# Attention jobs of a two-layer backbone: cached keys and values in a place of their own, prompt jobs between latent jobs in one pipeline of 60

**Profiler page.** How to read it: one execution, slowest core, us unless ns; L and a number is a source line. 1 busy time by engine, 2 the same in 40 slices (tenths; PEclk the granted TensorE clock), 3 DMA queues, 4 the chain that set the end, 5 groups by cost and what they waited for, 6 DMA issues and landing times.

```text
span 3282.0 us, 48326 instructions
## 1 busy us (share of the span) xinstructions
PE 2921.2 (89%) x19932; PEld 2623.6 (80%) x19932; DVE 1786.2 (54%) x2706; ACT 1307.2 (40%) x1918; POOL 337.2 (10%) x335
## 2 busy tenths in 40 slices
PE   7997988898879999969979888988599999999992
PEld 5996878566879899859958785668499899899991
DVE  2242434666642222252524345666488888888886
ACT  2114221354232122121242213542477777777772
POOL 0002121100210000010021211002100000000002
PEclk9996989699989999979969896999799999999996
DMA  5251120100022122232211201001599999999992
GB/s 205 78 186 67 53 104 2 57 1 1 14 90 75 61 90 71 79 140 77 78 68 53 105 1 57 1 1 56 218 351 366 365 357 376 354 359 371 357 367 104
DMA packets 76504, 477.22 MB, mean 145 GB/s; under 512 B 10224, under 2 KB 13808, under 8 KB 26864
## 3 DMA queue, kind: packets, MB, share of 16 engines
q1 hardware_dynamic: 52672, 316.84, 25.9%
q0 software_dynamic: 23616, 157.30, 12.7%
HBM read 455.49 MB, written 27.53 MB: 147 GB/s over the span
## 4 chain that ended last, share of the span: by engine, by line
PE 77%; DVE 9%; ACT 5%; issue 4%; DMA 3%; POOL 1%; SPq 0%; DVEq 0%; ACTq 0%
PE psum L1246 14%; PE psum L1145 10%; PE psum L819 8%; PE psum L1268 7%; PE psum L842 5%; PE psum L1175 4%; PE psum L928 4%; PE psum L1106 3%; PE psum L945 3%; DMA ring<-in_ada 2%; PE psum L1053 2%; PE psum L1011 2%; ACT stage_rounded L1552 2%; PE psum L1038 1%; PE psum L935 1%
## 5 line engine op out<-in xcount | busy, mean ns | idle before, releaser
L1246 PE MATMUL psum<-stage_rounded 128*128 128x256 f32 x3728 | 571.5, 287 | 11.4 <-DVE stage_rounded L1621 4.7
L1246 PEld LDWEIGHTS psum<-stage_rounded 128*128 128x128 f32 x3728 | 512.7, 191 | 28.5 <-DVE stage_rounded L1621 12.1
L1621 DVE TENSOR_TENSOR ring_rounded<-ring,stage_rounded 128x2048 fp32r<-128x2048 f32 (+1 forms) x145 | 319.3, 2216 | 2.4 <-ACT stage_rounded L1552 2.4
L1621 DVE TENSOR_TENSOR stage_rounded<-stage,stage_rounded 128x2048 fp32r<-128x2048 f32 (+1 forms) x144 | 318.0, 2223 | 0.0
L1552 ACT CAST stage_rounded<-ring 128x2048 fp32r<-128x2048 f32 (+1 forms) x145 | 269.2, 1862 | 45.1 <-PE psum L1268 28.9
L1552 ACT CAST stage_rounded<-stage 128x2048 fp32r<-128x2048 f32 (+1 forms) x144 | 268.5, 1869 | 44.9 <-PE psum L1268 28.7
L1268 PE MATMUL psum<-stage_rounded 128*128 128x512 f32 x940 | 251.8, 394 | 0.1
L1447 ACT ACTIVATE stage<-psum,arena 128x640 f32<-128x640 f32 (+1 forms) x180 | 126.4, 706 | 232.1 <-DVE arena L1943 232.1
L1246 PE MATMUL psum<-ring_rounded,stage_rounded 128*128 128x256 f32 x760 | 215.3, 283 | 0.0
L1268 PEld LDWEIGHTS psum<-stage_rounded 128*128 128x128 f32 x940 | 175.1, 188 | 42.9 <-DVE stage_rounded L1621 3.7
L1053 PEld LDWEIGHTS psum<-stage 128*128 128x128 f32 x1008 | 134.1, 203 | 69.6 <-issue 36.0
(11 more groups left out here) (299 smaller groups left out, 6137.9 us busy)
## 6 DMA issues: line engine op xcount, KB each, us to landing
ring<-in_ada SPq DMA_DIRECT2D x48, 1024.0 KB, 4.8
ring<-in_moe_gu SPq DMA_DIRECT2D x48, 1024.0 KB, 7.2
ring<-in_moe_gu POOLq DMA_DIRECT2D x47, 1024.0 KB, 7.8
stage<-in_moe_gu SPq DMA_DIRECT2D x46, 1024.0 KB, 7.9
stage<-in_moe_gu POOLq DMA_DIRECT2D x46, 1024.0 KB, 7.5
ring<-in_unit SPq DMA_DIRECT2D x22, 1024.0 KB, 4.7
stage<-in_moe_down SPq DMA_DIRECT2D x22, 1024.0 KB, 7.9
stage<-in_moe_down POOLq DMA_DIRECT2D x22, 1024.0 KB, 7.8
```

The lines of the kernel that those rows point to most:

```text
L1246: mm = pe.matmul(bank(h % 2, 0, 2 * P), r32(x[:, cols]), w[:, k, :], start=(k == 0 and m == 0), stop=(k == KD - 1 and m == 2))
L1621: v.tensor_tensor(r32(w), w, high(M_HIGH[q % M_HI][:, 0:n]), ALU.subtract).then_inc(v_mlo, 1)
```

**Old kernel.**

- time, median of 3 runs: 3284.35 us (3281.35 to 3284.42)
- the profiled execution: 3283.68 us
- its span: 3282.0 us
- granted TensorE clock, mean: 0.921
- TensorE busy: 2921.2 us (89%)
- VectorE busy: 1786.2 us (54%)
- ScalarE busy: 1307.2 us (40%)
- GpSimd busy: 337.2 us (10%)

**Task.**

```python
def softmax_attend(qi, k, v):
    s = jnp.einsum('bqhd,bkhd->bhqk', qi, k, preferred_element_type=jnp.float32) * HEAD_DIM ** -0.5
    p = jax.nn.softmax(s, axis=-1).astype(v.dtype)
    return jnp.einsum('bhqk,bkhd->bqhd', p, v)

def diff_attend(qi, k, v, lam):
    s = jnp.einsum('bqhid,bkhid->bhiqk', qi, k, preferred_element_type=jnp.float32) * DF_QK ** -0.5
    p = jax.nn.softmax(s, axis=-1)
    a = (p[:, :, 0] - lam * p[:, :, 1]).astype(v.dtype)
    return jnp.einsum('bhqk,bkhd->bqhd', a, v)

def neighbourhood_attend(q, k, v, kc, vc, rpb):
...
    s_loc = jnp.einsum('brjqhd,brwjkhd->bhrjqwk', qb, kb, preferred_element_type=jnp.float32) * scale + bias
    s_loc = jnp.where(valid[:, :, None, :], s_loc, NEG_INF)
    s_ctx = jnp.einsum('brjqhd,bmhd->bhrjqm', qb, kc, preferred_element_type=jnp.float32) * scale
...
    p = jax.nn.softmax(s, axis=-1).astype(v.dtype)
...

def latent_mixer(...):
...
    k_all = jnp.concatenate([kc, ck_df.reshape(B, Lc, H_DF, 2, DF_QK)], axis=1)
    v_all = jnp.concatenate([vc, cv_df], axis=1)
    oc = map_query_blocks(lambda qi: diff_attend(qi, k_all, v_all, lam), qc)
...
```

**Change tried.** The cached keys and values get a place in the DeltaNet rows and are loaded once DeltaNet has ended, ahead of the mask table. All 60 jobs run in one pipeline in a new order: four prompt jobs, then three pairs of a latent "df" job and a prompt job, then a latent "na" job, one of the remaining prompt jobs while there are any, and a latent "df" job in turn, with three latent "na" jobs at the end. The scores of a latent job are computed in three pieces (128, 192 and 320 columns) instead of two of 320, since the cached keys no longer lie beside the latent ones. The loops of ScalarE and VectorE change as TensorE's does.

```diff
@@ -117,6 +117,7 @@
 UNITS_DN = 5
 JOBS = TILES * (H_NA + H_DF)
 SLOTS = 6
+FIRST_PROMPT, FIRST_DIFF = 4, 3
 
 
 def constants():
@@ -244,6 +245,9 @@
         OT = R1[:, 0:KD * TOK].rearrange("p (k t) -> p k t", k=KD)
         OT_HI = R1[:, KD * TOK:2 * KD * TOK].rearrange("p (k t) -> p k t", k=KD)
 
+        CTX_K = {"na": FT[:, 6:9, 0:P], "df": FT[:, 9:12, 0:P]}
+        CTX_V = {"na": FT[:, 6, P:P + W_NA], "df": FT[:, 7, P:P + W_DF]}
+
         R2 = R12[:, FEAT_TILES * TOK + TILES * VT_W:]
 
         hid_hi, hid_lo, hi_r, acc_r, hth_r = parts(R12, UF * TOK, UF * TOK, 2 * RING_W, TILES * D, KD * TOK)
@@ -528,9 +532,14 @@
 
             return 2 * i + 3 - any(i + 1 == hi for lo, hi in ADA_BLOCKS)
 
-        jobs = [(0, kind, h) for kind in ("na", "df") for h in range(6)]
+        prompt = [(0, kind, h) for kind in ("na", "df") for h in range(6)]
         near, diff = ([(t, kind, h) for t in range(1, TILES) for h in range(6)] for kind in ("na", "df"))
-        jobs += near[:1] + [j for pair in zip(near[1:], diff) for j in pair] + diff[-1:]
+        jobs = prompt[:FIRST_PROMPT]
+        for n in range(FIRST_DIFF):
+            jobs += [diff[n], prompt[FIRST_PROMPT + n]]
+        later = prompt[FIRST_PROMPT + FIRST_DIFF:]
+        for n, j in enumerate(near):
+            jobs += [j] + later[n:n + 1] + diff[FIRST_DIFF + n:FIRST_DIFF + n + 1]
 
         NORMS = TILES + 2
@@ -587,10 +596,6 @@
 
         five_before = [sum(j[0] > 0 for j in jobs[:n]) for n in range(len(jobs) + 1)]
         N_FIVE = five_before[-1]
-        PROMPT_JOBS = H_NA + H_DF
-        LAST_PROMPT_NA, LAST_PROMPT_DF = H_NA - 1, PROMPT_JOBS - 1
-
-        SEGMENTS = ((0, PROMPT_JOBS), (PROMPT_JOBS, JOBS))
@@ -666,17 +671,17 @@
                 for d in range(2):
                     sp.wait_ge(v_dn[d], DN_V * UNITS_DN * l + DN_V * UNITS_DN)
                     sp.wait_ge(s_dn[d], DN_PE_N * UNITS_DN * l + DN_PE_N * UNITS_DN)
+                sp.dma_start(CTX_K["df"], ctx_df_k[l]).then_inc(s_ctx_df, 16)
+                sp.dma_start(CTX_V["df"], ctx_df_v[l]).then_inc(s_ctx_df, 16)
+                sp.dma_start(CTX_K["na"], ctx_na_k[l]).then_inc(s_ctx_na, 16)
+                sp.dma_start(CTX_V["na"], ctx_na_v[l]).then_inc(s_ctx_na, 16)
                 sp.dma_start(win_mask, const_in[:, C_BIAS:C_IOTA]).then_inc(s_bias_in, 16)
                 sp.dma_start(TT, table_in[l]).then_inc(s_bias_in, 16)
 
                 sp.wait_ge(s_kv_out, 64 * (l + 1))
-                for kind, k_src, v_src, first, v_at, last, s in (
-                        ("na", ctx_na_k, ctx_na_v, 3, 0, LAST_PROMPT_NA, s_ctx_na),
-                        ("df", ctx_df_k, ctx_df_v, 15, W_NA, LAST_PROMPT_DF, s_ctx_df)):
-                    sp.wait_ge(s_pv, JOBS * l + last + 1)
-                    sp.dma_start(FT[:, first:first + 3, 0:P], k_src[l]).then_inc(s, 16)
-                    sp.dma_start(VT[:, 0, v_at:v_at + W_NA], v_src[l]).then_inc(s, 16)
-
+
+                for d in range(2):
+                    sp.wait_ge(v_st[d], UNITS_DN * (l + 1))
                 sp.wait_ge(s_st_out, 128 * (l + 1))
                 sp.dma_start(RL[:, 2 * D:4 * D], ln_in[l, 0]).then_inc(s_ln, 16)
                 load(out_in[l, OUT_LOADS - 1], LOADS - 1)
@@ -1007,16 +1012,16 @@
                             pe.wait_ge(g_tab, H_NA * l + h + 1)
                             j0 = 7 - 2 * (t - 1) - 1
                             near_bias = tab[:, h, j0:j0 + ROWS, :].rearrange("p r k -> p (r k)")
-                            for g in range(2):
-                                pe.matmul(bank(b + g, 0, HALF), q, FT[rows, ki, g * HALF:(g + 1) * HALF],
-                                          start=True, stop=False, tile_position=pos)
+                            pe.matmul(bank(b, 0, P), q, CTX_K["na"][rows, h // 2, :], start=True, stop=True, tile_position=pos)
+                            pe.matmul(bank(b, P, HALF), q, FT[rows, ki, P:HALF], start=True, stop=False, tile_position=pos)
+                            pe.matmul(bank(b + 1, 0, HALF), q, FT[rows, ki, HALF:TOK], start=True, stop=False, tile_position=pos)
                             pe.matmul(bank(b, P, HALF), ident, near_bias[:, 0:HALF - P], start=False, stop=True)
                             mm = pe.matmul(bank(b + 1, 0, HALF), ident, near_bias[:, HALF - P:4 * P], start=False, stop=True)
                         else:
                             pe.wait_ge(s_ctx_df, 32 * (l + 1))
-                            for g in range(2):
-                                mm = pe.matmul(bank(b + g, 0, HALF), q, FT[rows, ki, g * HALF:(g + 1) * HALF],
-                                               start=True, stop=True, tile_position=pos)
+                            pe.matmul(bank(b, 0, P), q, CTX_K["df"][rows, h // 2, :], start=True, stop=True, tile_position=pos)
+                            pe.matmul(bank(b, P, HALF), q, FT[rows, ki, P:HALF], start=True, stop=True, tile_position=pos)
+                            mm = pe.matmul(bank(b + 1, 0, HALF), q, FT[rows, ki, HALF:TOK], start=True, stop=True, tile_position=pos)
                         mm.then_inc(s_score, 1)
 
                 def turn_probs(j):
@@ -1050,21 +1055,21 @@
 
                         pe.wait_ge(v_o, JOBS * l + j)
                     for s in range(n):
+                        values = VT[:, s, v_at:v_at + P] if s or t == 0 else CTX_V[kind][:, h // 2 * P:(h // 2 + 1) * P]
                         mm = pe.matmul(bank(7, 256, 256 + P), probT[j % 2][:, s * P:(s + 1) * P],
-                                       VT[:, s, v_at:v_at + P], start=(s == 0), stop=(s == n - 1))
+                                       values, start=(s == 0), stop=(s == n - 1))
                     mm.then_inc(s_pv, 1)
 
 
-                for lo, hi in SEGMENTS:
-                    scores(lo)
-                    scores(lo + 1)
-                    for j in range(lo, hi):
-                        if j > lo:
-                            mix_values(j - 1)
-                        turn_probs(j)
-                        if j + 2 < hi:
-                            scores(j + 2)
-                    mix_values(hi - 1)
+                scores(0)
+                scores(1)
+                for j in range(JOBS):
+                    if j:
+                        mix_values(j - 1)
+                    turn_probs(j)
+                    if j + 2 < JOBS:
+                        scores(j + 2)
+                mix_values(JOBS - 1)
 
 
                 for t in range(TILES):
@@ -1459,16 +1464,15 @@
                     link(act.activation(ss, ss, ACT.Ln))
                     act.activation(ss, ss, ACT.Exp, scale=-0.5).then_inc(a_rstd, 1)
 
-                for lo, hi in SEGMENTS:
-                    exps(lo)
-                    exps(lo + 1)
-                    for j in range(lo, hi):
-                        move_probs(j)
-                        if j + 2 < hi:
-                            exps(j + 2)
-                        for t in range(TILES - 1):
-                            if j == tile_end[t] + 2:
-                                output_norm(t)
+                exps(0)
+                exps(1)
+                for j in range(JOBS):
+                    move_probs(j)
+                    if j + 2 < JOBS:
+                        exps(j + 2)
+                    for t in range(TILES - 1):
+                        if j == tile_end[t] + 2:
+                            output_norm(t)
 
                 def out_high(c):
                     act.wait_ge(*fixed_landed(l, FIRST_OUT + c))
@@ -2004,24 +2008,23 @@
                     link(v.tensor_tensor(od, od, VT[:, t, 768:1024], ALU.mult))
                     v.tensor_tensor(heads(oc, H_DF), heads(oc, H_DF), subw.unsqueeze(1).broadcast_to([P, H_DF, HD]), ALU.mult).then_inc(v_fin, 1)
 
-                for lo, hi in SEGMENTS:
-                    maxima(lo)
-                    maxima(lo + 1)
-                    combine(lo)
-                    for j in range(lo, hi):
-                        if j > lo:
-                            outputs(j - 1)
-                        for t in range(TILES - 1):
-                            if j == tile_end[t] + 2:
-                                square_sums(t)
-                            if j == tile_end[t] + 4:
-                                normalize(t)
-                        move_last(j)
-                        if j + 1 < hi:
-                            combine(j + 1)
-                        if j + 2 < hi:
-                            maxima(j + 2)
-                    outputs(hi - 1)
+                maxima(0)
+                maxima(1)
+                combine(0)
+                for j in range(JOBS):
+                    if j:
+                        outputs(j - 1)
+                    for t in range(TILES - 1):
+                        if j == tile_end[t] + 2:
+                            square_sums(t)
+                        if j == tile_end[t] + 4:
+                            normalize(t)
+                    move_last(j)
```

(5 more changed lines are left out.)

**After the run.** New time over old: 1.0054, so slower.

The kernel after takes 3300.02 us (median of 4 runs, 3296.77 to 3304.24) against 3282.88 us before (4 runs), a ratio of 1.0054 with a 95% interval of 1.0041 to 1.0066. It is 17 us slower, where 18 us less were forecast.

What follows compares the result with a forecast made beforehand. Prompt jobs were taken as chains of short steps, mostly hand-overs, at low clock. Per layer 30 + 4 - 17 - 4 = 13 us, less 4 for the clock, leaves 9, or 18 for both: 3266 us, 8 in 10 between 3248 and 3281.

Steps and rivals of the forecast that it cites:

- Prompt phase and refill: Per layer: prompt jobs hold some 30 us and would cost 17 us in the mix; the saved refill is put at 4 us.
- The 1.4 us on average: TensorE time plus shorter look-ahead of a prompt job among latent ones, an estimate; 17 us for twelve against 30.
- The third score piece: Latent scores, 320 columns becoming 128 and 192: about 0.1 us in each of 48 jobs, 4 us per layer against the gain.
- the later mask table was harmless: Context loads delay the mask table by two or three microseconds, but its first reader comes later in the order.
- the sum: Per layer: 30 + 4 - 17 - 4 = 13 us gained at unchanged clock; 9 after the clock's 4 us.
- The clock was charged with 4 us a layer: Latent jobs come earlier, into the low clock, and are dearer there: 4 us per layer taken off the gain.
- The way to the other side: Ten 2 us waits a layer behind short jobs plus added products use up the gain: 3292 us; chance of slower 0.05.

**Why the prediction was wrong.**

The change made the kernel 17 us slower (3300.0 against 3282.9). The main cause is the new sequence of the jobs: with the cached data in the new place and one pipeline, but the old sequence, the kernel took 3281.5 us, so the new sequence alone costs 18.5 us. Two other parts nearly cancel: the new place alone, with its third score piece, costs 11 us (3295.0), and removing the break between prompt and latent jobs gives back 13.4 us (3295.0 to 3281.5).

In the traces the cost of the new sequence is the clock, not waiting. In the first layer's attention TensorE is idle 20.0 us after and 21.2 us with the old sequence, but busy 227.1 us instead of 218.4 for the same work, at a mean granted clock of 0.87 instead of 0.90; the second layer gives the same. It stands mostly in one place. In the old sequence the prompt tile's norm fell early, 46 us into the first layer's attention: TensorE waited 2.3 us, and the granted clock was 0.50 from 627.0 to 633.8 us. In the new sequence it falls right ahead of the first latent tile's norm: TensorE waits 2.3 us behind its table loads as well, but the granted clock is 0.50 from 675.4 to 689.0 us and again from 692.5 to 695.9. The six latent jobs around both norms take 34.6 us instead of 26.8, in both layers. These 2 x 7.8 us are as much as the whole difference of the attention stretches (494.0 against 479.1 us); the rest, a start shorter by 2.1 us a layer and later stretches dearer by 0.4, 0.6 and 0.7, nearly cancels. That the two norms stand side by side is the likely reason for the longer low clock, but it was not tested by itself.

One edit inside the sequence was timed by itself: the kind of job that ends a latent tile. When only the two kinds were swapped within each pair, so that a tile ends with a neighbourhood job, the time went from 3281.5 to 3294.1 us. ScalarE's two table loads for the tile's norm (1.28 us each) then run beside differential scores, and TensorE waits 2.3 us in one piece where it had waited 0.8 and 1.5 us; the passes behind the wait of 2.3 us were at the low clock at all six such places of the kernel after. The other 6 us (3294.1 to 3300.0, with intervals that overlap) belong to the prompt jobs between latent ones, the three early differential jobs and the place of the prompt tile's norm together; these were not separated. How the swap costs as much as 12.6 us is only half shown: the job stretches account for 6.3 us of it. With the norms moved one job later the kernel after got 5 us back, but there a wait of 3.2 us came up between the two neighbouring norms, so this does not settle what the waits of 2.3 us cost. The Trainium skill, "ScalarE: Activation LUTs", section "What ACT_TABLE_LOAD costs", gives about 1283 ns for a table load; the trace agrees with 1.28 us.

Step by step:

- That the break was costly and its removal would help was right. Prompt phase and refill were to shrink by 17 us a layer; removing the break brought 13.4 us for both layers, because the first latent scores moved into the gaps of the last prompt jobs and the clock came back sooner.
- The 1.4 us on average put down for a prompt job in the mix was too small. Between latent jobs it took 1.98 us (9.77 for a triple less 7.79 for a pair), against 1.66 us in a row for the first kind and 2.08 (601.70 to 603.78 us in the trace before) for the second, both at the low clock. So spreading the prompt jobs won nothing over a plain merge: 0.8 us of the 1.98 are waits of TensorE, as a short job covers neither the copy nor the output of its long neighbour.
- The third score piece was sized well in steady work: 4 us a layer forecast, 24 x 0.20 = 4.8 measured. It sits only in the differential scores (1.29 to 1.61 us), not in all 48 jobs. What was waved away with it, that the later mask table was harmless, was wrong in the old order: it held up one more prompt combination (1.93 instead of 0.35 us). With it the new place alone cost 11 us in both layers, against 8 in the sum.
- The clock was charged with 4 us a layer for latent work at the low level early on. That stretch was no worse after (93.9 us up to the 14th latent job at a granted clock of 0.78, 98.7 at 0.74 before). The low clock cost time at the tiles' ends instead, where the forecast did not look.
- The step that failed outright is the one left out: the sum had no term for what the order does at the end of a tile. The stretch of six latent jobs with the first latent tile's end went from 26.6 to 34.6 us in the first layer and from 27.7 to 34.6 in the second, 14.9 us together, with the prompt tile's norm now next to it and the granted clock at 0.75 instead of 1.00 and 0.94. With five prompt jobs moved to the front, so that the two ends lie apart, the stretch fell to 30.4 and 28.1 us; the time still was 3303.8 us, and in that kernel's trace the clock stayed low longer at the start (until 628 instead of 617 us).
- The way to the other side was named with the wrong size and place: ten waits of 2 us behind short jobs were feared, those were 0.8 us each, and the waits of over 2 us stand at the tiles' ends. That it ended on the slower side is thus not this rival come true.

**What to carry to other kernels.**

When a pipeline's order is changed, price the places where something rare is hung on a job number (here a norm's table loads two jobs behind a tile's last job, and its scaling four), not only the steady pair: a swap of two neighbours changes which work covers them, and another order can put two of them side by side. Compare the granted clock of such a stretch too, not only its idle time: here 0.8 us more of waiting came with 7 us of slower work. Make such a change in steps, each with its own time: here one pipeline gained 13 us and the new sequence beside it lost 18, and together they looked like one small failure. Fill gaps at a seam by letting the pipeline run through it; short jobs spread among long ones cost as much as in a row.

**What the runs showed of the hardware.**

- The granted clock fell at tile ends behind short idle times. From the 14th latent job on, TensorE waited 2.3 us behind a norm's table loads 18 times (six times each in the kernel after, the one with the prompt jobs ahead and the one with the differential job first), and the ten passes behind each wait took 2.01 to 2.51 us instead of 1.38. Behind waits of 1.5 us they were slow (2.39 to 2.50 us) 7 times in 20, over the kernel before and four of the changed ones. Nor did a longer wait always bring it: with two score pieces in the new sequence, ten passes behind waits of 2.47 and 2.64 us at the first latent tile's end took 1.38 us.
- In the first layer a tile's end at full clock throughout costs 26.6 to 26.8 us per six latent jobs, one with some low clock 27.9 to 30.9, and the prompt and first latent tile's ends together 33.2 to 34.6.
- With the same number of columns, three score pieces took 0.32 us longer than two where 32-row passes overlap, and nothing (1.28 against 1.27 us) where the passes of one 64-row group run one after the other.
- Single executions differed by a few microseconds outside the attention: the first attention job started between 576.2 and 580.0 us in the eight profiled kernels, whose order of work ahead of it is the same. Of a difference of 12.9 us between two spans only 6.3 lay where the two kernels differ.
